# Decoder layer on eight cores: own rings for raw and high weight tiles, Z0 first, projections split, the gated MLP plain, a new job order

## Chip, cores and metric

The kernel runs on the 8 cores of one Trainium2 chip, each with its own copy of the program. The metric is the device time of the slowest core in microseconds (us), as the median of the runs. TensorE is called PE, VectorE DVE, ScalarE ACT, GpSimd POOL and SyncE SP, as in the profile.

## What is computed

One decoder layer on 512 tokens with 1024 channels, in float32. Cut to what matters:

```python
h = rms_norm(x, norm1_w)
(q, k_c, v_c, k_s, v_s, k_w, v_w, g_nsa, z, xbc, dt_raw,
 gate_a, gate_b) = split_columns(h @ w_in, IN_SIZES)
y_a = nsa_mixer(q, k_c, v_c, k_s, v_s, k_w, v_w, g_nsa, ...)   # compressed, selected and window attention
y_b = ssd_mixer(z, xbc, dt_raw, ...)                           # conv of width 4, scan over 4 chunks, gate silu(z), norm
merged = sigmoid(gate_a) * (y_a @ w_proj_a) + sigmoid(gate_b) * (y_b @ w_proj_b)
x = x + merged @ w_out
x = x + conv_glu_ffn(rms_norm(x, norm2_w), ffn_w_up, ffn_conv_w, ffn_conv_b, ffn_w_down)
```

w_in is 1024 x 9808, w_proj_a 1024 x 1024, w_proj_b 2048 x 1024, w_out 1024 x 1024, ffn_w_up 1024 x 5632, ffn_w_down 2816 x 1024.

## The kernel before

Each core writes 64 of the 512 rows of the output. It sees a window of x (512 rows, the core's own rows last), and works on M = 66 own rows (64 and two ahead of them for the convolution of the MLP). Keys, values, B and x of the state-space part are computed for all 512 rows of the window; Q, C, z, the gates and all that comes after them for own rows alone. So every core reads all weights.

The weights come in 175 **units** of up to 128 x 1024 values (512 KB, two DMAs of 256 KB, issued by SP in `load`). Units belong to blocks, and BLOCKS is their order: KC0, KC1 (inputs of the compressed keys and values), S (gates and dt), Q, KS, B0, C, B1, X00, Z0, X01, X10, Z1, X11, KW, X20 to X31, GA, GB (gates of the merge), PB0, PB1, PA0, PA1 (projections), OUT0, OUT1, U0 to U5 (up projection) and DN (down projection). STEPS cuts the units into steps, the places at which PE multiplies; jobs that are not weights (attention heads, convolution taps, transposes, state products) are put at steps by `schedule`, with a small shift for each kind on ACT (ACT_LAG) and DVE (DVE_LAG). Each engine runs its own list in that order.

A unit is multiplied in one of two ways. **Plain** (`plain`, L770): the weights as they are loaded, float32, own rows as the stationary operand; the profile counts two instructions for each product of 512 columns, four for a unit. **Split** (`three`, L740 to L742): ACT copies the raw tile to a high part in fp32r (`high`, L1070), DVE makes the low part, raw minus high (`low`, L1368), and PE sums three products, high by high, high by low, low by high; a unit of own rows takes six. The other operand is split as well (hT_hi and hT_lo, for example). Plain are Z0, Z1, GA, GB, all PB, PA and OUT units and every third unit of U and DN.

Raw tiles and split parts share one numbering modulo SLOTS = 15 (TILE_OF, HIGH_OF, OWNER): a plain unit takes one place, a split unit two. SP waits with a load until the unit that had the place is done (mm_done). ACT and DVE split a unit LEAD = 5 units (LATE_LEAD = 4 in U and DN) before PE comes to it.

At the start SP and ACT issue the four 128-row tiles of x. ACT takes their squares (L1088), DVE the reciprocal roots (`rsqrt`, 12 small steps) and scales (L1388), PE transposes (L852), ACT and DVE evict with norm1_w into hT_hi (L1095) and hT_lo (L1393), and only then comes the first product. The compression weights cw1 and cw2 (4.3 MB) are loaded ahead of Q.

PSUM has four banks g for products of units (pairs in turn, BANKS) and four banks a for jobs. In the state-space part ACT copies each product of an X or B block twice out of its bank: to xraw (L1241) and, scaled, to xcx (L1242); then DVE adds three taps from xraw to xcx (L1609).

Of the kernel before, what the change touches and what calls it, by code (L numbers as in the profile page):

```python
# [79 lines left out]
BLOCKS = ("KC0", "KC1", "S", "Q", "KS", "B0", "C", "B1", "X00", "Z0", "X01", "X10", "Z1", "X11", "KW", "X20", "X21", "X30", "X31",  # L80
# [89 lines left out]

def schedule(lag):
# [1613 lines left out]
```

## Time and profile before

| | us |
|---|---|
| runs | 612.64, 555.61, 553.54 |
| median | 555.61 |
| the profiled execution | 556.7 |
| its span, slowest core (6) | 554.9 |
| spans of the other cores | 545.9 to 554.4 |
| PE, DVE, ACT busy | 523.8, 317.2, 280.6 |

The span is from the first to the last instruction of a core. Busy times of PE are those of instructions that overlap: the start of one to the start of the next is shorter than the busy time of one. HBM was read at 178 GB/s over the span (98.48 MB). Lines L.. are those of the kernel.

### The profile page before, as it was taken

What the parts mean: (1) busy time and instruction counts of PE and PEld (TensorE: products, weight loads), DVE (VectorE), ACT (ScalarE), POOL (GpSimd) and SP (SyncE); (2) the same over time, 40 slices, a digit from 0 to 9 for tenths busy, and PEclk for the clock granted to TensorE, in tenths of its full rate; (3) what the DMA queues carried; (4) which work ended last, traced back from release to release, by engine and by line L of the source; (5) the groups of instructions that cost most, each with busy time, mean ns of one, the idle gap of its engine ahead of it and who ended that gap; (6) DMA issues with size and microseconds to landing.
All of it is one profiled execution on the core that took longest, in us unless ns stands there. A gap on an engine that the chain in (4) does not pass through costs nothing.

```text
span 554.9 us, 7168 instructions; the slowest of 8 cores (545.9 to 554.9 us)
## 1 busy us (share of the span) xinstructions
PE 523.8 (94%) x2446; PEld 333.2 (60%) x2446; DVE 317.2 (57%) x681; ACT 280.6 (51%) x498; POOL 13.5 (2%) x43
## 2 busy tenths in 40 slices
PE   0897999999999999999999999999999999989896
PEld 0784598877864884688778785454433345545342
DVE  4833873697825454864685546652411467777863
ACT  4605833546466672965336637522000357777751
POOL 2030000000000000000000000000000000000000
PEclk9998899999999999999999999999999999999999
DMA  8798720439327323220415345665688589999992
GB/s 217 163 294 283 206 99 1 117 97 281 113 76 226 118 76 115 77 76 16 139 49 175 118 152 161 208 205 190 198 276 252 163 263 321 293 322 291 305 324 98
DMA packets 65957, 99.22 MB, mean 179 GB/s; under 512 B 9048, under 2 KB 27840, under 8 KB 65922
## 3 DMA queue, kind: packets, MB, share of 16 engines
q1 hardware_dynamic: 65634, 97.72, 58.1%
q10 hardware_dynamic: 288, 1.05, 0.7%
q8 instruction: 20, 0.33, 0.2%
q14 instruction: 15, 0.12, 0.1%
HBM read 98.48 MB, written 0.26 MB: 178 GB/s over the span
## 4 chain that ended last, share of the span: by engine, by line
PE 79%; SPq 7%; ACT 4%; DMA 3%; DVE 3%; issue 2%; DVEq 0%; ACTq 0%
PE g L770 25%; PE g L740 12%; PE g L742 12%; PE g L741 12%; PE a L736 5%; SPq L663 3%; PE a L880 3%; SPq L626 3%; PE a L975 3%; DMA wraw<-in_w_in 2%; PE a L1010 2%; DMA wraw<-in_ffn_w_down 2%; ACT w_split L1070 2%; PE a L955 1%; PE a L956 1%
## 5 line engine op out<-in xcount | busy, mean ns | idle before, releaser
L1368 DVE TENSOR_TENSOR w_split<-wraw,w_split 128x1024 fp32r<-128x1024 f32 (+1 forms) x89 | 106.7, 1216 | 62.8 <-ACT w_split L1070 62.5
L1070 ACT ACTIVATE w_split<-wraw 128x1024 fp32r<-128x1024 f32 (+1 forms) x89 | 92.6, 1056 | 51.8 <-DMA wraw<-in_w_in 27.4
L740 PE MATMUL g<-hT_hi,w_split 128*128 128x512 f32 x192 | 79.2, 412 | 1.6 <-DVE hT_lo L1393 1.6
L742 PE MATMUL g<-hT_hi,w_split 128*128 128x512 f32 x192 | 75.4, 392 | 0.0
L741 PE MATMUL g<-hT_lo,w_split 128*128 128x512 f32 x192 | 74.9, 390 | 0.0
L770 PE MATMUL g<-wraw,htail 128*66 128x512 f32 x128 | 60.0, 592 | 0.0
L1609 DVE SCALAR_TENSOR_TENSOR xcx<-xraw,pcol,xcx 128x511 f32<-128x511 f32 (+2 forms) x60 | 42.8, 743 | 7.7 <-ACT xcx L1242 7.4
L1222 ACT ACTIVATE sneg<-sneg,negmx 66x512 f32<-66x512 f32 x32 | 23.1, 721 | 41.0 <-DVE negmx L1580 41.0
L740 PEld LDWEIGHTS g<-hT_hi,w_split 128*128 128x128 f32 x192 | 36.2, 188 | 10.8 <-issue 2.7
L740 PE MATMUL g<-w_split,hT_hi 128*128 128x512 f32 (+2 forms) x88 | 37.8, 429 | 4.4 <-ACT cst L1148 3.6
L741 PEld LDWEIGHTS g<-hT_lo,w_split 128*128 128x128 f32 x192 | 36.2, 188 | 7.8 <-issue 1.0
L742 PEld LDWEIGHTS g<-hT_hi,w_split 128*128 128x128 f32 x192 | 36.0, 188 | 8.0
L741 PE MATMUL g<-w_split,hT_hi 128*128 128x512 f32 (+2 forms) x88 | 35.6, 404 | 0.0
L742 PE MATMUL g<-w_split,hT_lo 128*128 128x512 f32 (+2 forms) x88 | 35.6, 404 | 0.0
L1580 DVE CUSTOM_DVE_ANT_0 sneg<-a,hbias 66x512 f32<-66x512 f32 x32 | 21.8, 682 | 14.9 <-PE a L956 8.4
L770 PE MATMUL g<-wraw,yT 128*66 128x512 f32 x64 | 29.3, 593 | 0.6 <-DVE yT L1686 0.6
L740 PE MATMUL g<-w_split,h2T_hi 128*66 128x512 f32 x60 | 28.1, 469 | 1.7 <-DVE w_split L1368 1.7
L770 PEld LDWEIGHTS g<-wraw,htail 128*66 128x66 f32 x128 | 16.5, 138 | 21.2 <-issue 19.2
L770 PE MATMUL g<-wraw,h2T 128*66 128x512 f32 x56 | 26.3, 592 | 0.0
L742 PE MATMUL g<-w_split,h2T_lo 128*66 128x512 f32 x60 | 23.7, 394 | 0.0
L741 PE MATMUL g<-w_split,h2T_hi 128*66 128x512 f32 x60 | 23.6, 393 | 0.0
L975 PEld LDWEIGHTS a<-vst,pT 128*66 128x66 f32 x256 | 19.9, 139 | 5.8 <-issue 4.0
(277 smaller groups left out, 813.0 us busy)
## 6 DMA issues: line engine op xcount, KB each, us to landing
wraw<-in_w_in SPq DMA_DIRECT2D x152, 256.0 KB, 3.5
wraw<-in_ffn_w_up SPq DMA_DIRECT2D x88, 256.0 KB, 6.7
wraw<-in_ffn_w_down SPq DMA_DIRECT2D x44, 256.0 KB, 8.8
wraw<-in_w_proj_b SPq DMA_DIRECT2D x32, 256.0 KB, 3.2
wraw<-in_w_proj_a SPq DMA_DIRECT2D x16, 256.0 KB, 3.3
wraw<-in_w_out SPq DMA_DIRECT2D x16, 256.0 KB, 4.9
cw<-in_cmp_wk SPq DMA_DIRECT2D x1, 2048.0 KB, 15.3
cw<-in_cmp_wv SPq DMA_DIRECT2D x1, 2048.0 KB, 18.0
```

What stands on the lines that cost most here:

```text
L626: sp.dma_start(to, frm).then_inc(w_loaded[TILE_OF[u] % SLOTS], 16)
L736: ins = nc.tensor.transpose(dst, src, ident[0:n, 0:n])
L740: nc.tensor.matmul(dst, lhs[0], rhs[0], start=first, stop=False)
L741: nc.tensor.matmul(dst, lhs[0], rhs[1], start=False, stop=False)
L742: return nc.tensor.matmul(dst, lhs[1], rhs[0], start=False, stop=last)
L770: ins = nc.tensor.matmul(bank[0:M, :], tail_of(name)(k)[0], w[:, kk, 512 * p:512 * (p + 1)], start=k == 0, stop=k == OWN_SRC[name][2] - 1)
L975: ins = nc.tensor.matmul(bank_p[0:M, 0:DH], pT[n % 2][:, M * j:M * (j + 1)], vst[:, j, h // R, :], start=j == 0, stop=j == NT - 1)
L1070: A.activation(w_split[:, i % SLOTS, 0:n], wraw[:, TILE_OF[u] % SLOTS, 0:n], ACT.Copy).then_inc(w_hi, 1)
L1222: A.activation(s[:, :], s[:, :], ACT.Exp, scale=-1.0, bias=negmx[n % 2][:, :], accum_out=rsum[n % 4][:, :]).then_inc(p_exp, 1)
L1368: V.tensor_tensor(w_split[:, s, 0:n], wraw[:, s, 0:n], w_split[:, HIGH_OF[u] % SLOTS, 0:n].bitcast(F32), ALU.subtract).then_inc(w_lo, 1)
L1580: V.tensor_tensor_reduce(sneg[n % 2][:, :], bank_s[0:M, :], hbias[n % 2][:, :], -1.0, 3e38, ALU.add, ALU.min, negmx[n % 2][:, :]).then_inc ...
L1609: ins = V.scalar_tensor_tensor(xcx[:, q, back:T], xraw[:, q, 0:T - back], col(0, c), xcx[:, q, back:T], ALU.mult, ALU.add)
```

## The change

- **Rings.** Raw tiles have a ring of their own, wraw, of RAWS = 10 tiles; low parts have ten places of the same number (w_low), high parts five (w_high, HIGHS = 5). From the third unit after the start of OUT0 (MORE_FROM) four more raw and low tiles join, in the space of the keys and values. The split of a unit stands four units ahead (LEAD = 4).
- **Own rows first.** The slice of x with own rows (xtl, 0.27 MB) and norm1_w are loaded first, transposed as they are and multiplied by norm1_w into htail; Z0 moves to the front and is multiplied from htail; the reciprocal root (tail_rstd) is applied where Z0 is evicted. The tiles of x come in two pairs between the units of Z0 and KC, and hT is made in two halves of 256 columns (`transposed`, h_bank). KC0 and KC1 are multiplied half by half, 256 columns at a time. cw1 and cw2 are loaded behind the third unit of Q, the small parameters between the units.
- **Split and plain.** PB, PA and OUT are split, and with them their operands yT, yaT and mT. Plain are Z0, Z1, GA, GB, all of U, and DN but for its first unit. C now comes after B1.
- **Taps from PSUM.** xraw goes; the three taps read the product's bank, and the bank is released by the third tap. xcx has two buffers. The squares for the norm of the keys (evK) and a copy of kn move from DVE to ACT.
- **Job order.** SHIFT moves single jobs by up to seven steps, the lags and the spacing of the heads (3.8 and 2.8 steps to 3.0 and 2.6) change.

At the start of PE's list, in before: a transpose of parameters, the transposes of x, then products of KC0 with 512 columns.

```order
L736 MATMUL a<-ident,prow 128x128
L852 MATMUL g<-ident,xt 128x128 x4
L852 MATMUL a<-ident,xt 128x128 x4
...
L740 MATMUL g<-hT_hi,w_split 128x512
L741 MATMUL g<-hT_lo,w_split 128x512
L742 MATMUL g<-hT_hi,w_split 128x512
```

The same place after: nrow is norm1_w, ysm the space that holds the own rows of x at that time, L931 the plain products of Z0.

```order
L880 MATMUL a<-ident,nrow 128x8
L880 MATMUL a<-ident,ysm 128x66 x8
L931 MATMUL g<-wraw,htail 66x512 x6
L912 MATMUL a<-ident,xt 128x128 x16
L931 MATMUL g<-wraw,htail 66x512 x10
L884 MATMUL g<-hT_hi,w_high 128x256
L885 MATMUL g<-hT_lo,w_high 128x256
L886 MATMUL g<-hT_hi,w_low 128x256
```

Three units of Z0 stand ahead of the transposes of the first two tiles of x, five behind them, and the products of KC0 have 256 columns.

On SP, the first loads before:

```order
L644 DMA xt<-in_x 128x1024 x2
L647 DMA prow<-in_norm_w 8x128 x2
L647 DMA prow<-in_ssm_norm_w 16x128
L647 DMA prow<-in_ffn_conv_w 44x128
L647 DMA prow<-in_ffn_conv_b 44x128
L626 DMA wraw<-in_w_in 128x2x256 x4
```

And after:

```order
L787 DMA ysm<-in_x 66x1024
L788 DMA nrow<-in_norm_w 8x128
L770 DMA wraw<-in_w_in 128x512 x4
L798 DMA xt<-in_x 128x1024 x2
L770 DMA wraw<-in_w_in 128x512 x2
L803 DMA prow<-in_ffn_conv_w 88x128
```

The tiles of x went behind own rows and two units of Z0, and all of them are now on SP's queue.

DVE in the projections, from the merge of PB (mrg from sg_b) to that of PA and the first half of x1, before:

```order
L1698 SCALAR_TENSOR_TENSOR mrg<-sg_b,g 66x512 x2
L1702 SCALAR_TENSOR_TENSOR mrg<-sg_a,g 66x512
L1706 TENSOR_TENSOR mrg<-mrg 66x512
L1702 SCALAR_TENSOR_TENSOR mrg<-sg_a,g 66x512
L1706 TENSOR_TENSOR mrg<-mrg 66x512
L1712 TENSOR_TENSOR x<-g,xtail 66x512
```

And the part of it from the second merge of PB on, after (w_low<-wraw,w_high is the split of one unit):

```order
L1884 SCALAR_TENSOR_TENSOR mrg<-sg_b,g 66x512
L1534 TENSOR_TENSOR w_low<-wraw,w_high 128x1024
L1888 SCALAR_TENSOR_TENSOR mrg<-sg_a,g 66x512
L1892 TENSOR_TENSOR mrg<-mrg 66x512
L1534 TENSOR_TENSOR w_low<-wraw,w_high 128x1024
L1868 SCALAR_TENSOR_TENSOR mT_lo<-a,mT_hi 128x264
L1534 TENSOR_TENSOR w_low<-wraw,w_high 128x1024
...
L1888 SCALAR_TENSOR_TENSOR mrg<-sg_a,g 66x512
L1892 TENSOR_TENSOR mrg<-mrg 66x512
L1534 TENSOR_TENSOR w_low_more<-wraw_more,w_high 128x1024 x2
L1868 SCALAR_TENSOR_TENSOR mT_lo<-a,mT_hi 128x264
```

Splits now stand between the merges and ahead of the second low part of mT, on which OUT0's third unit waits.

The core of the diff:

```diff
-SLOTS, LEAD, LATE_LEAD = 15, 5, 4
+RAWS, MORE, HIGHS, LEAD = 10, 4, 5, 4
...
-BLOCKS = ("KC0", "KC1", "S", "Q", "KS", "B0", "C", "B1", "X00", "Z0", "X01", "X10", "Z1", "X11", "KW", "X20", "X21", "X30", "X31",
+BLOCKS = ("Z0", "KC0", "KC1", "S", "Q", "KS", "B0", "B1", "C", "X00", "X01", "X10", "Z1", "X11", "KW", "X20", "X21", "X30", "X31",
...
-PLAIN_BLOCKS = ("Z0", "Z1", "GA", "GB", "PB0", "PB1", "PA0", "PA1", "OUT0", "OUT1")
-PLAIN = frozenset(u for u, x in enumerate(UNITS) if x[0] in PLAIN_BLOCKS or x[0][0] in "UD" and u % 3 == 0)
+CAND = [u for u, x in enumerate(UNITS) if x[0] in ("Z1", "GA", "GB") or x[0][0] in "UD" and not (x[0] == "DN" and x[1] == 0)]
+EXTRA_PLAIN = tuple(CAND)
+PLAIN = frozenset(u for u, x in enumerate(UNITS) if x[0] == "Z0") | frozenset(EXTRA_PLAIN)
...
+    ("x1T", 0): 1, ("x1T", 1): 1,
+    ("yz", 0): -1, ("yz", 1): 3, ("yz", 2): -1,
...
-SPACING = (3.8, 2.8)
+SPACING = (3.0, 2.6)
...
+            sp.dma_start(xtl, io["x"][T0:T, :]).then_inc(xl_loaded, 16)
+            sp.dma_start(nrow[:, :], io["norm1_w"].rearrange("l (b p) -> (l b) p", p=P)).then_inc(n_loaded, 16)
...
+            for u in [0, 1, 2, 3, 4, 5, kc, 6, 7, kc + 1, kc + 2, kc + 3] + list(range(kc + 4, len(UNITS))):
+                for i in {2: (0, 1), kc + 2: (2,), kc + 3: (3,)}.get(u, ()):
+                    sp.dma_start(xt[:, i, :], x_v[:, i, :]).then_inc(x_loaded[i], 16)
...
-                if u == FIRST["Q"]:
+                if u == FIRST["Q"] + 3:
...
-                i, n = HIGH_OF[u], size(u)
-                if i >= SLOTS:
-                    act.wait_ge(mm_done, OWNER[i - SLOTS] + 1)
+                i = SPLIT_UNITS.index(u)
+                if i >= HIGHS:
+                    act.wait_ge(mm_done, SPLIT_UNITS[i - HIGHS] + 1)
...
+            for h in range(2):
+                dve.wait_ge(tl_fill, h + 1)
+                V.tensor_tensor(htail[:, 4 * h:4 * h + 4, :], tiles_of(bankA[h]), over(ncol[:, 4 * h:4 * h + 4], 4, M),
+                                ALU.mult).then_inc(ht_ready, 1)
...
-                    ins = V.scalar_tensor_tensor(xcx[:, q, back:T], xraw[:, q, 0:T - back], col(0, c), xcx[:, q, back:T],
-                                                 ALU.mult, ALU.add)
+                    y = xc(name)[:, q, back:T]
+                    ins = V.scalar_tensor_tensor(y, bank_of(blk, q % 2)[:, 0:T - back], col(0, c), y, ALU.mult, ALU.add)
                     if back == 3:
-                        ins.then_inc(conv_done, 1)
+                        ins.then_inc(g_rel[BANKS[blk][q % 2]], 1)
...
+                elif kind in ("yaT", "mT"):
+                    t, k = (yaTs if kind == "yaT" else mTs), 4 * ev[1]
+                    wait_hi(dve, ev)
+                    V.scalar_tensor_tensor(t[1][:, k:k + 4, :], tiles_of(job_bank(ev)), 1.0 if kind == "yaT" else 0.5,
+                                           t[0][:, k:k + 4, :].bitcast(F32), ALU.mult, ALU.subtract).then_inc(released(ev), 1)
```

## Rows read from the trace of the kernel before

**Rows 1.** The page: PE's busy time, granted clock and traffic in 40 slices.
```profile
PE 523.8 (94%) x2446; PEld 333.2 (60%) x2446; DVE 317.2 (57%) x681; ACT 280.6 (51%) x498; POOL 13.5 (2%) x43
...
PEclk9998899999999999999999999999999999999999
...
GB/s 217 163 294 283 206 99 1 117 97 281 113 76 226 118 76 115 77 76 16 139 49 175 118 152 161 208 205 190 198 276 252 163 263 321 293 322 291 305 324 98
```
**Rows 2.** Windows by stage: length, each engine's busy time (instructions), PEclk, DMA share, GB/s.
```profile
0.00:21.30 21.30, 6.32 (x34) 5.45 (x34) 12.37 (x38) 9.48 (x16) 3.80 (x19) 1.00 0.79 207
21.30:68.80 47.50, 42.94 (x175) 29.59 (x176) 26.37 (x35) 25.01 (x42) 4.70 (x16) 0.93 0.85 244
68.80:378.30 309.50, 307.02 (x1617) 223.06 (x1617) 185.72 (x445) 166.02 (x298) 4.98 (x8) 1.00 0.41 124
378.30:443.00 64.70, 64.08 (x227) 24.52 (x224) 17.68 (x44) 10.63 (x21) 0.00 (x0) 1.00 0.69 217
443.00:550.30 107.30, 103.39 (x401) 50.58 (x399) 73.82 (x121) 69.44 (x123) 0.00 (x0) 1.00 0.92 284
```
**Rows 3.** PE's waits from 0 to 69 us: total, times, longest.
```profile
PE a L736 <- DMA prow<-in_ffn_conv_b: 12.3, 1, 12.3
PE g L740 <- ACT cst L1148: 3.6, 1, 3.6
```
**Rows 4.** PE's waits from 443 to 555 us.
```profile
PE g L740 <- DVE w_split L1368: 3.2, 2, 1.7
```
**Rows 5.** The chain that ended last: start, length, instructions.
```profile
70.45 7.58 PE a L880 x32
...
144.64 0.47 PE a L975 x8
...
409.64 0.25 PE a L736 x4
409.89 15.45 PE g L770 x36
...
446.43 1.72 PE g L770 x4
...
450.92 1.72 PE g L770 x4
```
**Rows 6.** Groups by form: shapes, count, busy, mean ns, idle before.
```profile
L1368 DVE TENSOR_TENSOR w_split<-wraw,w_split 128x1024 fp32r<-128x1024 f32 x88 | 106.0, 1220 | 62.8 <-ACT w_split L1070 62.5
L1070 ACT ACTIVATE w_split<-wraw 128x1024 fp32r<-128x1024 f32 x88 | 91.9, 1059 | 51.8 <-DMA wraw<-in_w_in 27.4 <-DMA wraw<-in_ffn_w_down 11.0 <-DMA wraw<-in_ffn_w_up 9.5
...
L740 PEld LDWEIGHTS g<-hT_hi,w_split 128*128 128x128 f32 x192 | 36.2, 188 | 10.8 <-issue 2.7 <-DVE w_split L1368 0.3
...
L1609 DVE SCALAR_TENSOR_TENSOR xcx<-xraw,pcol,xcx 128x511 f32<-128x511 f32 x20 | 14.9, 744 | 7.4 <-ACT xcx L1242 7.4
...
L1241 ACT ACTIVATE xraw<-g 128x512 f32<-128x512 f32 x20 | 11.9, 595 | 17.6 <-PE a L736 9.6 <-PE g L742 7.9
...
L1536 DVE SCALAR_TENSOR_TENSOR kll<-a,pcol,khh 128x512 fp32r<-128x512 f32 x8 | 6.0, 746 | 0.8 <-ACT khh L1205 0.7
```
**Rows 7.** Groups of DVE from 378 to 443 us.
```profile
L1690 DVE TENSOR_TENSOR h2T_lo<-h2T,h2T_hi 128x264 fp32r<-128x264 f32 x1 | 0.4, 432 | 0.5 <-ACT h2T_hi L1295 0.5
```
**Rows 8.** Timeline: squares, root and scaling of x, and PE's first product of KS.
```profile
11.55 1.06 ACT L1088 ACTIVATE sqj<-xt 128x1024 f32<-128x1024 f32 x1 [1.03 <-DMA xt<-in_x]
...
10.61 0.17 DVE L1350 TENSOR_SCALAR newton<-stat 128x2 f32<-128x2 f32 x1 [6.29 <-ACT sqj L1088]
...
12.98 1.42 DVE L1388 TENSOR_SCALAR xt<-xt,rstd 128x1024 f32<-128x1024 f32 x2
...
68.81 0.48 PE L740 MATMUL g<-w_split,hT_hi 128*128 128x512 f32 x1
```
**Rows 9.** Windows: the same columns, first 10 us and a full queue.
```profile
0.00:10.00 10.00, 0.00 (x0) 0.00 (x0) 3.03 (x6) 3.28 (x5) 3.80 (x19) 1.00 0.79 190
...
30.00:35.00 5.00, 5.00 (x24) 4.11 (x23) 2.19 (x8) 0.00 (x0) 2.08 (x8) 1.00 1.02 296
```

More of the change, by code:

```diff
@@ L146 @@
 for _u, _x in enumerate(UNITS):
-    if _x[0] not in KV_COL:
+    if _x[0] in ("KC0", "KC1"):
+        if _x[0] == "KC0" and _x[1] == 0:
+            STEPS += [(_u + 2 * b + i, 4 * half + t) for half in range(2) for b in range(2) for i in range(2) for t in range(4)]
+    elif _x[0] not in KV_COL:
         STEPS += [(_u, t) for t in range(4 if _x[0] in WIN_COL else 1)]
@@ L175, in at @@
     def at(step, *jobs):
-        side.setdefault(step, []).extend(jobs)
+        for job in jobs:
+            side.setdefault(step + SHIFT.get(job, 0), []).append(job)
     def knorm(step, br, half):
@@ L181, in knorm @@
         at(step + 2, ("kn", br, half))
+    kc = STEPS.index((FIRST["KC0"], 0))
+    at(2, ("square", 0), ("square", 1), ("rstd", 0), ("scale", 0))
+    at(4, ("hT", 0))
+    at(6, ("early", FIRST["KC0"]))
+    at(kc, ("early", FIRST["KC0"] + 1))
+    at(kc + 3, ("square", 2))
+    at(kc + 4, ("early", FIRST["KC1"]))
+    at(kc + 6, ("square", 3), ("rstd", 1))
+    at(kc + 7, ("early", FIRST["KC1"] + 1))
+    at(kc + 8, ("scale", 1))
+    at(kc + 14, ("hT", 1))
+    at(kc + 16, ("early", FIRST["S"]))
+    at(kc + 20, ("masks",))
+    at(end("KC0"), ("params",), ("whole",))
     at(end("KC0") + 1, ("stack", 0))
@@ L248, in schedule @@
         at(f + 21, ("yd", g))
-    attention(end("KS") + 12, SPACING[0], 0)
+    attention(end("KS") + 11, SPACING[0], 0)
     at(end("KS") + 5, ("bias",))
@@ L433, in program @@
         spt = [sb(f"spt{i}", [P, NT, SH], c=early) for i in range(5)]
+        prow = sb("prow", [P, 3, P], c=early)
         early.close()
         middle = ExitStack()
-        xraw = sb("xraw", [P, 4, T], c=middle)
-        xcx = sb("xcx", [P, 4, T], c=middle)
+        xcx_ = [sb(f"xcx{i}", [P, 4, T], c=middle) for i in range(2)]
         xd2 = sb("xd2", [P, 3, T], c=middle)
@@ new lines, in _ @@
+            sp.dma_start(xtl, io["x"][T0:T, :]).then_inc(xl_loaded, 16)
+            sp.dma_start(nrow[:, :], io["norm1_w"].rearrange("l (b p) -> (l b) p", p=P)).then_inc(n_loaded, 16)
+            kc = FIRST["KC0"]
+            small = [(prow[r0:r0 + n, slot, :], src) for slot in (1, 0, 2) for r0, src, n in PARAMS[slot]]
+            for half in range(2):
+                c = slice(DH * half, DH * (half + 1))
+                small += [(prow[QG:QG + 1, 0, c], io["nsa_q_gain"]), (prow[KG:KG + 3, 0, c], io["nsa_k_gain"][0])]
@@ L790, in products @@
                     return
+                n0, n1 = 0, T
+                if name in ("KC0", "KC1"):
+                    n0, n1 = 256 * (t // 4), 256 * (t // 4 + 1)
                 if name in WIN_COL:
-                    parts, kks = (t % 2,), range(2 * (t // 2), 2 * (t // 2) + 2)
+                    parts, kks = (t % 2,), range(2 * (t // 2 % 2), 2 * (t // 2 % 2) + 2)
                 else:
@@ L981, in _ @@
                     pe.wait_ge(xc_ready, SILU.index(("B", 1)) + 1)
-                    transposes([(bank[:, P * g:P * (g + 1)], xcx[:, g, P * c:P * (c + 1)]) for g in range(G)]
+                    transposes([(bank[:, P * g:P * (g + 1)], xc("B")[:, g, P * c:P * (c + 1)]) for g in range(G)]
                                ).then_inc(t_fill, 1)
```

507 lines of the change are left out of this document (311 added, 196 removed), and 18 rows, old and new, of the table SHIFT.

## The prediction

> **What bounds the kernel now.** I read the page first. TensorE (PE) is busy in 94% of the span, at a granted clock of 9 tenths or more in all but two of 40 slices, which are those from 42 to 69 us [rows 1]. So the time is the sum of PE's instructions plus the few places where PE waits or runs at its lower level. The table by stage [rows 2] says where these are: 21.3 us before the first product with 6.3 us of work in them, then 47.5 us with 42.9 busy at a mean clock of 0.93, then 309.5 us in which PE is idle for 2.5 us in all, then the projections (64.7 us, 0.6 idle) and the up and down projections (107.3 us, 3.9 idle). The waits confirm it: in the first 69 us the first transpose waits 12.3 us and one product 3.6 us [rows 3]; after 443 us two products wait 3.2 us for a split on VectorE [rows 4]. Loads run at 309 GB/s only near the end (mean of slices 34 to 39), and at 124 GB/s in the middle stage [rows 1, 2]. An edit thus pays if it takes work from PE, or fills the first 69 us.
>
> **Prices.** The chain of waits gives start-to-start times, which the busy times of overlapping matmuls do not. 36 plain instructions take 15.45 us, 0.429 each; a plain product of 512 columns is two, and a plain unit (1024 columns) four, 1.72 us. Between the plain units at 446.43 and 450.92 lie 4.49 us, so the two split units between them take 2.77, 1.385 each. Four transposes of own rows take 0.25 [rows 5]. One split costs ScalarE 1.06 us and VectorE 1.22, or about 1.17 where several follow each other [rows 6]. So a unit that turns from plain to split takes 0.335 us from PE and gives 2.2 us to the other two; the other way PE pays 0.335.
>
> **Up and down projections.** Of 66 units 22 are plain before; after, 65 are, and only k 0 of DN is split. PE's work before is 22 x 1.72 + 44 x 1.385 + 11 x 0.25 = 101.5 us; the stage took 107.3, so 5.8 us were waits and restarts. After: 65 x 1.72 + 1.4 + 2.75 = 115.9 us. Does anything else still add to it? A unit is 524 KB; at 309 GB/s it lands every 1.70 us, and PE now takes one every 1.76 with its transposes. With ten raw tiles, and fourteen from the third unit of OUT0 on, loads stay ahead, and no split stands before a product. So the old waits go and PE alone is the bound: 115.9 - 107.3 = +8.6 us. At 270 GB/s a unit would land every 1.94 us and PE would gain 0.18 on each, 12 us over the stage, less than the 19 us that a lead of eleven units is worth; so I give the loads no price, and 1 us in the range.
>
> **PB, PA, OUT.** 32 units turn from plain to split: -32 x 0.335 = -10.7 us on PE. VectorE had 17.7 us of work in this stage, of it 3.6 for three splits of U units that go away [rows 2, 6]. It now gets 28 splits within the stage (four are made under GB) at 1.17 = 32.8, and 8 low parts of yT, yaT and mT at 0.43 = 3.5 [rows 7]: 14.1 + 32.8 + 3.5 = 50.4 us in a stage that has 64.7 - 10.7 = 54. That is 93% of an engine that must also wait for ScalarE and PE at each step. Two places have no slack: yT 3, behind yd, yz, the square, a reciprocal root of 12 small steps and four splits, about 11 us against 7 steps (9.7 us) on PE; and mT 1, behind a merge, an addition, two splits and its own two parts, 4.5 us against two steps (2.8). I take 4 us of new PE waits for both, 0 and 10 as ends. Stage: -6.7 us.
>
> **The middle.** The same products, with Z0 gone (that is counted in the front). The copies to xraw go: 20 x 0.6 = 12 us of ScalarE [rows 6]; the squares of evK move from VectorE to it. Both engines are busy for 60% of this stage or less [rows 2], 63% of it without Z0, so neither pays on PE. The taps now read PSUM: the row with an SBUF source takes 0.744 us, the nearest with a PSUM source (kll) 0.746 [rows 6], so 60 x 0.002 = 0.1 us, hidden. But a bank is now free only after the third tap and not after ScalarE's reads. For X00, X10 and X20 this falls in the last steps before the bank's next user, by the table. Also, with five high tiles and a lead of four, the split of unit u + 4 may start only when unit u - 1 is done, so ScalarE's whole queue (exponentials of the attention, evictions) goes in step with PE. Before, a high part waited for a tile some 7 units back. I take +1.5 us net for the stage, -2.5 (all its idle time gone) and +12 (0.3 us at each of 40 split units) as ends. Beside this stands a rule: the Trainium skill ("VectorE: DVE Perf Modes", the errata section) gives a VectorE operation 62 cycles more with a PSUM than with an SBUF source. By that page, as an estimate, 60 taps would cost 3.9 us more of VectorE; the two rows above differ by 2 ns, and the sum would stay as it is by either, unless the banks are late.
>
> **The front.** Before, at 68.8 us PE had done KC0, KC1, S and Q and begins KS [rows 8]. After, it does Z0 too, 8 x 1.72 = 13.8 us which the middle no longer has. When does it reach KS? By loads: the slice of x 0.27 MB, Z0 4.19, x 2.10, KC 2.10, S 0.33, Q 4.19, the compression weights 4.33 (now behind the third unit of Q) and small ones 0.25: 17.8 MB. The trace's first 10 us bring 1.9 MB, and a full queue moves 296 GB/s [rows 9]; I take 286, for the small loads between: 15.9 / 0.286 = 56, so Q's last unit lands at about 66 us, is split by 68.3 and used by 69.7. By PE: own rows land at about 5 us, are transposed, and the first plain product runs near 7 (before it was the first product at 21.3). The clock is at its lower level at first. The third unit of Z0 is queued behind x 0 and x 1, and PE then has the 16 transposes of these before it: x 1 lands at 11.7 us (2.4 MB), then a square and its read (1.5 with the wait), a root of 2.4, two scalings (1.4) [rows 8] give about 17, transposes to 18.9. Five units of Z0 to 27.5, as they land. The first halves of KC wait for their last tile (8.7 MB, 34.6 us, split by 37) and end near 39.8. The second halves need x 3 (32.7 us) through the same chain and start near 42.5. They now are 192 products of 256 columns in place of 96 of 512. No row has this. One of 512 takes 0.227 with all 128 weights (2.77 / 12 with 66). Half is 0.114; the one row with 256 moving columns (L880, plain, x32 in 7.58 us, 0.237 [rows 5]) exceeds half a plain one by 0.022. The other end is the weight load's own 0.188 [rows 6], if it can't run under so short a product. I take 0.12, near the first end: 23.0 us for 21.8 before, with ends 22 and 36. So the second halves end at 54, S at 59.5, Q at 70.6. Both ways give 70 to 71; with 70.8 the front gains 13.8 + 68.8 - 70.8 = 11.8 us. Ends 4 (loads at 250 GB/s, or PE at its lower level for another 7 us) and 14.
>
> **The sum.** 554.9 - 11.8 + 1.5 - 6.7 + 8.6 = 546.5 us; the end (last product at 550.3, output) stays. The program took 1.8 us more than its span (556.7), and 1.1 more than the median shown (555.6), so the median should be 546.5 + 1.8 - 1.1 = 547.2: **547 us**, 1.5% less than before. About 2% is what a measurement of this kernel can tell from no change, so below 544.5 counts as faster and above 566.7 as slower.
>
> **Rivals.** (a) *PE stays dense everywhere.* The projections keep up (-10.7), the middle loses its 2.5 us, the front gains 13.6: 554.9 - 13.6 - 2.5 - 10.7 + 8.6 + 0.7 = 537. For it: PE hides nearly all there is today; against: 93% of VectorE in the projections. (b) *The loads are the front.* PE starts Z0 early, but what it needs for KS comes at the same rate with 4.2 MB more ahead; at 250 GB/s the front gives 4, not 11.8: 555, no change. For it: the first 21.3 us ran at 207 GB/s [rows 2], with small loads issued in them; against: 296 once big ones are queued. (c) *Short products are paced by their weight loads*, the one that ends slower than before: in KC0 and KC1, 192 x (0.188 - 0.12) = +13 us, PE being the later of the two there: 560. It decides from 0.165 us a product on (8.6 / 192 over 0.12). Against it: 64-column products with 66 weights go at 0.06 each in the chain (x8 in 0.47 [rows 5]), a third of the 0.188 of one load, so loads do run under short products. (d) *Step by step.* ScalarE tied to PE makes attention late in the middle: +12 instead of 1.5: 557.5. (e) The change doesn't start PE earlier, as Z0 needs its own rows, ncol and const tiles: then only the transposes' wait moves; 559. I hold this unlikely, the whole slice being 0.27 MB at the head of the queue.
>
> **Chances.** Forecast 0.52 (541 to 552), (a) 0.20, (b) 0.10, (c) 0.07, (d) 0.09, (e) 0.02. Faster by over 2%: (a) and a fifth of the forecast, 0.30. Slower by over 2%: a part of (c), (d) and (e) where two meet, 0.06. Same: 0.64. The range that leaves out 2 in 10 reaches into (a) and (c): 536 to 560.
>
> **What would show it.** First product before 9 us, Z0 done near 27, KS begun near 71 with loads at 280 GB/s or more till then; 256-column products 0.12 apart; PE waits for yT_lo and mT_lo of some us together, with VectorE over 90% busy in the projections; U and DN in about 116 us without a wait, loads near 300 GB/s. It is wrong if KS begins after 76 or before 67, if KC's products are over 0.15 apart, or if PE's idle time between KS and PB is above 6 us.

## The result and the profile after

The changed kernel takes 555.3 us (median of 20 runs, 554.1 the lowest), the kernel before 553.5 beside it (20 runs, 552.3 the lowest): a ratio of 1.0036, with a 95% interval of 1.0024 to 1.0048. So the change makes the kernel slower by 0.4%. 547 was predicted, 8.4 us less than the 555.6 from which it was reckoned. In some executions of any kernel the cores of one die run at a lower clock and take longer; they are left out of every ratio, and so are cores 6 and 7 of one profile below. The profiled execution spans 553.0 us on its slowest core, core 1 (550.3 to 553.0 over the eight), against 554.9 on core 6 before (545.9 to 554.9).

The page of the changed kernel, same parts as [rows 1]:

```profile
PE 528.5 (96%) x2529; PEld 333.6 (60%) x2529; DVE 307.2 (56%) x693; ACT 271.5 (49%) x492; POOL 18.5 (3%) x43
...
PEclk9999999999999999999999999999999999999999
...
GB/s 213 292 240 286 299 299 39 9 145 87 126 131 42 74 80 224 105 49 39 115 76 77 76 40 154 210 208 199 269 291 329 306 319 315 312 306 315 315 166 19
```

The windows by stage on core 1, columns as in [rows 2]: up to the first product, up to KS, up to PB0, the projections, U and DN.

```profile
0.00:8.14 8.14, 1.31 (x10) 1.13 (x10) 4.87 (x16) 2.71 (x5) 3.79 (x19) 1.00 0.66 151
8.14:76.45 68.31, 61.08 (x337) 41.93 (x338) 39.18 (x80) 37.54 (x64) 9.71 (x16) 1.00 0.97 284
76.45:377.10 300.65, 298.74 (x1605) 220.58 (x1604) 188.96 (x449) 165.62 (x297) 4.98 (x8) 1.00 0.36 106
377.10:432.30 55.20, 51.21 (x268) 30.36 (x267) 45.62 (x71) 34.18 (x42) 0.00 (x0) 1.00 0.89 278
432.30:548.50 116.20, 116.15 (x314) 39.58 (x314) 27.31 (x79) 31.42 (x84) 0.00 (x0) 1.00 0.87 271
```

| term, us | predicted | measured, slowest cores | how |
|---|---|---|---|
| front (KS later, Z0's 13.8 in it) | -11.8 | -6.2 | 13.8 + 68.8 - 76.45 |
| middle (comp1 to PB0) | +1.5 | +5.0 | 297.9, for 308.0 - 13.8 - 1.4 |
| projections (PB0 to U0) | -6.7 | -9.3 | 55.2 for 64.5 |
| U and DN | +8.6 | +8.7 | 116.2 for 107.5 |
| sum, with 0.1 of the end | -8.4 | -1.9 | 553.0 for 554.9 |

(comp1 is the first product with the compression weights; it now stands one step of KS later, so one step, 1.4 us, less lies in the middle.) PE's waits up to 80 us, which answer to [rows 3]:

```profile
PE a L880 <- DMA nrow<-in_norm_w: 5.1, 1, 5.1
PE g L931 <- DMA wraw<-in_w_in: 3.4, 2, 1.7
PE g L884 <- DVE w_low L1534: 2.3, 2, 1.9
PE a L912 <- DVE xt L1573: 1.6, 1, 1.6
PE g L884 <- ACT zs L1446: 1.4, 1, 1.4
```

zs is where ScalarE puts Z0's product when it empties its banks; till then the first products of KC1 have no bank. The marks of the front in PE's timeline (start, length): first product of Z0, the first of KC and two later ones, the second transposes, the first product behind them, S, Q and KS.

```profile
8.14 1.12 PE L931 MATMUL g<-wraw,htail 128*66 128x512 f32 x1 [1.75 <-DMA wraw<-in_w_in]
...
28.92 0.68 PE L884 MATMUL g<-hT_hi,w_high 128*128 128x256 f32 x1
...
29.56 0.28 PE L886 MATMUL g<-hT_hi,w_low 128*128 128x256 f32 x1
29.68 0.28 PE L884 MATMUL g<-hT_hi,w_high 128*128 128x256 f32 x1
...
42.45 0.71 PE L912 MATMUL a<-ident,xt 128*128 128x128 f32 x5
...
44.23 0.36 PE L884 MATMUL g<-hT_hi,w_high 128*128 128x256 f32 x1
...
56.02 0.40 PE L884 MATMUL a<-hT_hi,w_high 128*80 128x512 f32 x1
...
62.05 0.42 PE L884 MATMUL g<-w_high,hT_hi 128*66 128x512 f32 x1 [0.30 <-PE a L886]
...
76.45 0.39 PE L884 MATMUL g<-w_high,hT_hi 128*128 128x512 f32 x1
```

Products of 256 columns follow each other in 0.12 us, as assumed. PE's waits behind 377 us, beside [rows 4]: 3.6 us in the projections, then 0.3 before the first product of U and none after it.

```profile
PE a L880 <- DVE mrg L1892: 1.2, 2, 1.0
PE a L880 <- DVE ysm L1850: 1.0, 1, 1.0
PE g L884 <- DVE mT_lo L1868: 0.8, 1, 0.8
PE g L884 <- DVE mrg L1884: 0.6, 1, 0.6
PE g L931 <- DVE h2T_lo L1876: 0.3, 1, 0.3
```

**What the stage borders hide.** The middle waits less than before (1.8 us shown, 2.5 of idle time before) and yet takes 5 us more than its work should. Part of it only crossed a border. PE's groups by form in the projections (count, busy us, mean ns), in the kernel before:

```profile
L1010 PE MATMUL a<-xd,Bt 128*128 128x512 f32 x6 | 2.7, 592 | 0.0
L975 PE MATMUL a<-vst,pT 128*66 128x64 f32 x32 | 2.6, 222 | 0.0
L736 PE MATMUL a<-ident,ysm 66*128 66x66 f32 x12 | 1.2, 226 | 0.0
...
L736 PE MATMUL a<-ident,sneg 66*128 66x66 f32 x8 | 0.8, 225 | 0.0
...
L955 PE MATMUL a<-khh,qs 128*66 128x512 f32 x1 | 0.8, 798 | 0.0
...
L956 PE MATMUL a<-kll,qs 128*66 128x512 f32 x1 | 0.4, 394 | 0.0
```

The same groups in the changed kernel, where the scores have none:

```profile
L1131 PE MATMUL a<-vst,pT 128*66 128x64 f32 x24 | 1.9, 222 | 0.0
...
L1166 PE MATMUL a<-xd,Bt 128*128 128x512 f32 x2 | 1.0, 592 | 0.0
...
L880 PE MATMUL a<-ident,ysm 66*128 66x66 f32 x8 | 0.8, 229 | 1.0 <-DVE ysm L1850 1.0
...
L880 PE MATMUL a<-ident,sneg 66*128 66x66 f32 x4 | 0.4, 226 | 0.0
```

Two fp32 products of st (four instructions), eight small products, eight transposes and the scores of one head stood behind PB0's first product before, and stand ahead of it now: 4 x 0.43 + 0.5 + 0.5 + 0.5 = 3.2 us. Like for like the middle is at +1.8 and the projections at -6.1, near what was predicted. The sum of the two is what counts.

**What the waits hide.** The rest is in the products themselves. The two rows of PE's timeline below stand at the start and right behind the end of an unbroken run of 24 split products of 128 columns by 512, in the kernel before:

```profile
190.26 0.40 PE L740 MATMUL g<-hT_hi,w_split 128*128 128x512 f32 x1
...
195.72 0.40 PE L975 MATMUL a<-vst,pT 128*66 128x64 f32 x4
```

And of one of 72 in the changed kernel:

```profile
101.67 0.50 PE L884 MATMUL g<-w_high,hT_hi 128*128 128x512 f32 x1
...
118.56 0.38 PE L880 MATMUL a<-ident,kn 128*128 128x128 f32 x2
```

5.46 us for 24 are 0.2275 each, 16.89 for 72 are 0.2346. Over all such neighbours from 30 to 420 us the mean start to start is 0.2291 to 0.2292 before and 0.2329 to 0.2330 after, on each of the eight cores; products with 66 columns of own rows take some 0.231 in both. The modelled end of a product (0.40 us) covers this, and no view of waits shows it. One difference of the two builds touches just these: hT_hi lies at byte 71552 of a partition before (a multiple of 64) and at 76896 after (32 over one). Of the 5344 bytes more ahead of it, yT's second part takes 4224, a multiple of 64; the odd 32 come from three small tiles, yw, ncol and tail_rstd.

### The profile page after: what moved, and what is told of

Same layout as the page of the kernel before. It is cut to its first block, busy times and chain, and to the rows that moved or that the text cites. A ratio compares the mean times of both kernels' runs of the same rounds, so it can differ in the third digit from the quotient of the medians.

```text
span 553.0 us, 7414 instructions; the slowest of 8 cores (550.3 to 553.0 us)
## 1 busy us (share of the span) xinstructions
PE 528.5 (96%) x2529; PEld 333.6 (60%) x2529; DVE 307.2 (56%) x693; ACT 271.5 (49%) x492; POOL 18.5 (3%) x43
## 4 chain that ended last, share of the span: by engine, by line
PE 81%; DVE 6%; SPq 5%; DMA 4%; ACT 2%; issue 2%; DVEq 0%; ACTq 0%
PE g L931 29%; PE g L884 11%; PE g L885 11%; PE g L886 11%; PE a L880 5%; PE a L1131 3%; PE a L1037 3%; SPq L807 3%; DVE w_low L1534 2%; SPq L770 2%; PE a L1166 2%; DMA xt<-in_x 2%; DMA wraw<-in_w_in 2%; PE a L1112 1%; PE a L1113 1%
## 5 line engine op out<-in xcount | busy, mean ns | idle before, releaser
L1534 DVE TENSOR_TENSOR w_low<-wraw,w_high 128x1024 fp32r<-128x1024 f32 (+1 forms) x74 | 88.9, 1214 | 38.6 <-ACT w_high L1226 37.8
L1226 ACT ACTIVATE w_high<-wraw 128x1024 fp32r<-128x1024 f32 (+1 forms) x74 | 77.5, 1053 | 42.4 <-PE g L886 27.8
L884 PE MATMUL g<-hT_hi,w_high 128*128 128x512 f32 (+1 forms) x224 | 84.9, 379 | 1.4 <-ACT zs L1446 1.4
L885 PE MATMUL g<-hT_lo,w_high 128*128 128x512 f32 (+1 forms) x224 | 81.1, 362 | 0.0
L886 PE MATMUL g<-hT_hi,w_low 128*128 128x512 f32 (+1 forms) x224 | 81.0, 362 | 0.0
L931 PE MATMUL g<-wraw,htail 128*66 128x512 f32 x128 | 60.7, 610 | 3.4 <-DMA wraw<-in_w_in 3.4
L931 PE MATMUL g<-wraw,h2T 128*66 128x512 f32 x128 | 56.6, 592 | 0.3 <-DVE h2T_lo L1876 0.3
L884 PEld LDWEIGHTS g<-hT_hi,w_high 128*128 128x128 f32 x224 | 42.2, 189 | 9.4 <-DVE w_low L1534 1.6
L1777 DVE SCALAR_TENSOR_TENSOR xcx<-g,pcol,xcx 128x511 f32<-128x511 f32 (+2 forms) x60 | 43.9, 742 | 5.9 <-ACT xcx L1403 5.2
L886 PEld LDWEIGHTS g<-hT_hi,w_low 128*128 128x128 f32 x224 | 42.1, 188 | 7.2
L885 PEld LDWEIGHTS g<-hT_lo,w_high 128*128 128x128 f32 x224 | 42.2, 189 | 6.3 <-issue 0.5
L884 PE MATMUL g<-w_high,hT_hi 128*128 128x512 f32 (+2 forms) x88 | 36.6, 416 | 2.6 <-DVE w_low L1534 2.3
L931 PEld LDWEIGHTS g<-wraw,h2T 128*66 128x66 f32 x128 | 17.0, 138 | 33.4 <-issue 33.4
L931 PEld LDWEIGHTS g<-wraw,htail 128*66 128x66 f32 x128 | 17.2, 142 | 31.8 <-issue 25.2
L931 PE MATMUL g<-wraw,aT 128*66 128x512 f32 x60 | 26.2, 592 | 0.0
## 6 DMA issues: line engine op xcount, KB each, us to landing
wraw_more<-in_ffn_w_up SPq DMA_DIRECT2D x24, 256.0 KB, 10.7
```

The costliest lines, as they stand in the source:

```text
L884: nc.tensor.matmul(dst, lhs[0], rhs[0], start=first, stop=False)
L885: nc.tensor.matmul(dst, lhs[0], rhs[1], start=False, stop=False)
L886: return nc.tensor.matmul(dst, lhs[1], rhs[0], start=False, stop=last)
L931: ins = nc.tensor.matmul(bank[0:M, :], tail_of(name)(k)[0], w[:, kk, 512 * p:512 * (p + 1)], start=k == 0, stop=k == OWN_SRC[name][2] - 1)
L1226: A.activation(high_of(u), raw_of(u), ACT.Copy).then_inc(w_hi, 1)
L1534: V.tensor_tensor(low_of(u), raw_of(u), high_of(u).bitcast(F32), ALU.subtract).then_inc(w_lo, 1)
```

## The experiments

**Same kernel, same chip: is the pace the chip's?** c_before is the kernel before, c_after the changed one, without an edit.

> The kernel before, unchanged, profiled beside the others. Its split products of 128 weight columns and 512 moving ones follow each other in 0.2286 to 0.231 us in the first trace of before, in 0.232 to 0.2335 in that of after. If the placement of hT sets this (in SBUF hT_hi lies at byte 71552 before, a multiple of 64, and at 76896 after, which is 32 over one), this run shows 0.229 to 0.230 again. If the difference is one of the chip or of the hour, it shows some other number, near that of the other runs of this call. Middle (first product of comp1 to first product of PB0): 308 us.

Middle 308.0 us on cores 0 to 5, products at 0.2290 to 0.2292 us. It is the kernel's pace and not the chip's.

> The changed kernel, unchanged, beside the others on their chip: 555.3 us, middle 297.9 us on every core, KS begun at 73.7 to 76.5, 0.233 us a product of 128 rows.

556.1 us, ratio 1.0046 (1.0030 to 1.0062), middle 297.9 on all eight cores; KS began at 73.1 to 79.5, wider than in the first trace.

**Placement of hT**, both ways: h_align on the changed kernel, before_shift on the kernel before. Each puts 32 bytes ahead of hT and 32 behind it, so that of all else only the tiles of U and DN that later take hT's space move against the multiples of 64.

```
+        sb("gap0", [P, 8])
         early = ExitStack()
         hT = [sb("hT_hi", [P, KD, T], F32R, early), ...
...
         sb("h_space", [P, 2 * KD * T])
+        sb("gap1", [P, 8])
```

> The changed kernel with 32 bytes left free ahead of hT and 32 behind it, so that hT lies on a multiple of 64 bytes again; nothing else is moved against such multiples. Theory (placement): 660 products of the middle and 24 of S at 0.229 instead of 0.233, 2.6 us, and as much again on jobs that read nothing of hT is not expected; the middle takes 295 us instead of 297.9, the whole 2.5 to 3.5 us less than the changed kernel (ratio to before 0.998). Rival (the taps that read PSUM, or the denser work of VectorE, hold PE up by a little at each product): no change, 0.233, 297.9 us, ratio 1.0036. Rival (chip): 0.233 in the kernel before too.

> The kernel before with the same two gaps of 32 bytes, which there move hT off a multiple of 64 bytes. Theory (placement): products with 128 rows of hT at 0.233 us instead of 0.229, the middle 308.0 + 2.5 = 310.5 us on the cores of an undisturbed die. Rival (the gap helped the changed kernel for another reason): 308.0 us.

h_align: 552.8 us (551.9 to 553.5); the middle is 295.4 to 295.6 on all cores, 2.4 less, and products with 128 rows of hT take 0.2283 to 0.2286. before_shift (one run, 555.3 us, beside 553.6 for the kernel before): 310.1 on all cores, 2.1 more, products at 0.2330 to 0.2331. The same run of 72 products in h_align:

```profile
99.77 0.50 PE L886 MATMUL g<-w_high,hT_hi 128*128 128x512 f32 x1
...
116.23 0.38 PE L882 MATMUL a<-ident,kn 128*128 128x128 f32 x2
```

And the one of 24 in before_shift:

```profile
189.24 0.40 PE L742 MATMUL g<-hT_hi,w_split 128*128 128x512 f32 x1
...
194.84 0.34 PE L977 MATMUL a<-vst,pT 128*66 128x64 f32 x3
```

16.46 us against 16.89, and 5.60 against 5.46. The placement is the cause, in either kernel; taps that read PSUM and the chip are not. h_align ran once more, as the base of two others (h_align2):

> The changed kernel with hT on a multiple of 64 bytes once more, as the base of the next two on their chip: 552.8 us, KS begun on the eight cores between 73.1 and 79.5, one or two of them late, and the slowest core of a run being one of these.

553.8 us, ratio to before 0.9969 (0.9952 to 0.9986). This alone puts the changed kernel on the other side of before, if by 0.3%.

**Every third unit of U and DN plain again.**

```
-CAND = [u ... if x[0] in ("Z1", "GA", "GB") or x[0][0] in "UD" and not (x[0] == "DN" and x[1] == 0)]
+CAND = [u ... if x[0] in ("Z1", "GA", "GB") or x[0][0] in "UD" and u % 3 == 0]
```

> The changed kernel with only every third unit of U and DN plain, as before; all else as changed. Theory (PE alone bounds this stage, and with fourteen raw tiles loads stay ahead): PE's work is 101.5 us in place of 116.2, loads of 66 units less a lead of 14 are 27 MB and need 88 us at 309 GB/s, VectorE has 44 splits of 1.17 = 51 us and 27 us of other work; the stage takes 102 to 106 us and the kernel 10 to 14 us less than the changed one, ratio to before 0.98. Rival (loads or splits bind it as before): 107 us, 9 us less, ratio 0.987. Second rival (loads fall behind without the plain units' slower pace, at 271 GB/s as in the changed kernel's stage): 34.6 MB less the lead, 100 us, no wait till the end, then 3 to 6 us more: 108 to 111.

546.95 us (546.3 to 547.8), 8.4 less than the changed kernel's 555.3 (9.2 less than the 556.1 of c_after). That is nearer to the rival's 9 than to the theory's 10 to 14. On core 2 the stage goes from 434.4 us to a last product that ends at 539.9: 105.5 us for 116.2. A window of this stage, u_third's core 2:

```profile
434.40:532.00 97.60, 95.19 (x374) 47.05 (x375) 72.24 (x118) 68.05 (x124) 0.00 (x0) 1.00 1.01 316
```

The same part in the changed kernel, core 1:

```profile
434.00:532.00 98.00, 98.00 (x273) 33.87 (x272) 26.82 (x78) 31.42 (x84) 0.00 (x0) 1.00 1.00 313
```

PE is done sooner though the queues move no more: the loads were full in both, but with PE faster the stage ends with fewer tiles in hand. With every third unit plain PE is idle for 2.4 of the 97.6 us, with nearly all plain for none of 98: so the stage's +8.7 us are the step from what waits and loads allow (105.3 to 107.1 us on the eight cores) up to what PE needs for plain tiles (116.2). Of the gain up to 2 us are lost again in the projections, which take 55.2 to 57.3 us by core; VectorE now has splits of U in them.

**PB, PA and OUT plain.**

```
-PLAIN = frozenset(u for u, x in enumerate(UNITS) if x[0] == "Z0") | frozenset(EXTRA_PLAIN)
+PLAIN = frozenset(u for u, x in enumerate(UNITS) if x[0] == "Z0" or x[0][:2] in ("PB", "PA", "OU")) | ...
```

> The changed kernel with PB, PA and OUT on plain tiles: one fp32 product on the high part of y, ya and m read as fp32 in place of the three of split parts. The low parts of these three are made and not used, so the output lacks them. Theory (the stage's gain of 9.5 us is the price of 32 units, 0.335 each, less what still waits): the stage PB to U takes 55.2 + 10.7 less up to 3.9 of waits = 62 to 66 us, the kernel 7 to 11 us more than the changed one, ratio to before 1.017. Rival (the gain came from the new order of jobs there, not from the splits): 55 to 58 us, ratio 1.004 to 1.008.

This kernel uses the high parts of y, ya and m alone, so their low parts are missing from its output. The stage takes 60.5 to 60.6 us on all cores, without a wait, against 55.2: 5.3 us more, the kernel 561.6, 6.3 more. That is below the 62 to 66 us of the first theory and above the 55 to 58 of the rival. The splits are worth 5.3 and not 10.7, since 3.6 us of waits come with them and 1.8 are not shown as waits. Plain at 60.5, with the 3.2 us that moved, makes 63.7 against 64.5 before: the new order alone gave the stage under 1 us.

**The front.** Five runs ask what sets it. The first moves a job on VectorE alone:

```
-    at(end("KC1") + 1, ("stack", 1))
+    at(end("KC1") + 1 + (3 if lag is DVE_LAG else 0), ("stack", 1))
```

> The changed kernel with VectorE's two additions of the compression's second input (cst_1 and cst + position, 2 x 1.23 us) placed three low parts later, behind the one that the sixth unit of Q waits for. In the changed kernel PE waits 1.9 us there and KS begins at 76.45 on core 1. Theory (two operations stand in the queue ahead of the split): the wait goes, nothing else is late by then, KS begins at 74 to 74.6, comp1 as much earlier. Rival (the loads set Q's pace: a unit of Q takes PE 1.385 us and lands every 1.7 to 1.8): the wait is found again at the seventh and eighth unit, KS begins at 75.5 or later.

In the changed kernel two additions stand ahead of the low part of Q's sixth unit, as VectorE's timeline has it:

```profile
66.84 1.23 DVE L1534 TENSOR_TENSOR w_low<-wraw,w_high 128x1024 fp32r<-128x1024 f32 x1 [0.86 <-ACT w_high L1226]
67.98 2.48 DVE L1644 TENSOR_TENSOR cst<-cst,pcol 128x1024 f32<-128x1024 f32 x2
70.38 2.35 DVE L1534 TENSOR_TENSOR w_low<-wraw,w_high 128x1024 fp32r<-128x1024 f32 x2
```

Moved behind it (one run, 556.3 us), KS begins at 74.9 to 76.7, no earlier. The waits in Q are gone; core 0 waits 1.9 us and core 6 0.9 before KS's first product instead, the other six 0.3 at most. The wait comes back as the rival has it, though one unit later than it says.

cw_late loads the compression weights behind Q, cw_less only the key half of them, which it uses for the values too, so its compressed values are not those of the layer:

```
-                if u == FIRST["Q"] + 3:
+                if u == FIRST["KS"]:
```
```
-                    for t, name in zip(cw1 + cw2, ("cmp_wk1", "cmp_wv1", "cmp_wk2", "cmp_wv2")):
+                    for t, name in ((cw1[0], "cmp_wk1"), (cw2[0], "cmp_wk2")):
```

> The changed kernel with the compression weights (4.33 MB) loaded behind the last unit of Q instead of ahead of its fourth. Theory (in the front the loads bind: 17.8 MB stand ahead of KS's first product and the queue is full): Q's last five units land some 9 to 14 us earlier, PE does S and Q without a wait, KS begins at 74 (56.0 + 5.6 + 11.1 + 1.1), and comp1, two steps on, then waits for the weights: all that is ahead of them has to be moved in either case, so they land at 75 to 80, PE gains 0 to 2.4 us to comp1's end. Rival (Q's waits come from the order on VectorE alone): Q's waits stay near 2.3 us and KS begins at 76.

> The changed kernel with only the key half of the compression weights loaded (2.16 MB fewer ahead of KS) and used for both halves, so the compressed values are made with the key's weights. Theory (from S on the loads set the pace of the front, a unit of Q landing when ScalarE asks for it): the last five units of Q land 7 us earlier, no wait in Q, KS begins 12.3 us after Q's first product instead of 11.7 to 14.4 (median 12.4), at 73.5 to 74.5 on all cores, so about 1 us is gained and the spread between cores shrinks; all ahead of Q stays (first product of S at 55.4 to 57.5), since those loads stand ahead of the compression weights. Rival (the loads hold up nothing): no change at all, spread 73.7 to 76.5.

Neither theory on cw_late held: KS began at 76.7 to 83.9 and its one run took 564.0 us. Two windows of its core 4 show why:

```profile
50.00:55.00 5.00, 5.00 (x45) 5.00 (x44) 4.54 (x13) 2.30 (x4) 2.01 (x3) 1.00 0.36 107
55.00:60.00 5.00, 5.00 (x44) 5.00 (x44) 1.49 (x3) 4.63 (x10) 4.21 (x11) 1.00 0.43 111
```

From 50 to 60 us the loads run at 107 to 111 GB/s, where core 1 of the changed kernel has 276 to 299: SyncE waits 7.8 us for a raw tile that KC's second half still reads, all ten being full. In the changed kernel the 4.33 MB of compression weights, which need no raw tile, fill this gap. Then they stand ahead of KS's tiles, and PE waits 6.0 us. With cw_less Q takes 11.69 us on all eight cores, without a wait; in the changed kernel 11.7 to 14.4 (c_after: seven cores 11.7, core 7 14.9). But KS still began at 73.4 to 77.1, its median 75.3 against 74.9 and 76.1 in the two traces of the changed kernel, though Q's last tile landed at 59.6 to 63.2 us instead of 67.0 to 75.0. So its theory (73.5 to 74.5 on all cores, a smaller spread) missed too. The spread comes from ahead of Q. From its second transposes to KS PE works without a gap but for 0.3 us, as on core 7:

```profile
45.80:77.09 31.29, 30.99 (x195) 24.01 (x194) 23.62 (x34) 24.69 (x44) 9.71 (x16) 1.00 0.82 242
```

This stretch takes 31.2 to 31.3 us on all eight cores of cw_less, and 31.2 to 31.4 on seven of c_after. There KS begins when PE comes to the second transposes and 31.3 us more have passed, and no load has a part in it.

zs_early and zs_align take PE's wait for Z0's banks away, the second on top of h_align:

```
-    ("evZ", 0): 6, ("evZ", 1): 1,
+    ("evZ", 0): 1, ("evZ", 1): 1,
```

> The changed kernel with the eviction of Z0 (two silus, 1.24 us, on ScalarE) five steps earlier, behind the first high part of KC0. PE waits 1.4 us for it at 36.5. Theory (a wait that hides another): PE then waits for the second unit of KC1, whose low part came at 39.5, and for x's second half, scaled at 40.8; the second transposes begin at 41 to 42 instead of 42.45, the first product of S at 55 to 55.6 instead of 56.0. Rival (this wait is the front's own): all 1.4 us are gained, 54.6.

> h_align with the eviction of Z0 five steps earlier on ScalarE, ahead of the two squares of x's second half, which wait for their loads. Theory (ScalarE's order ties a bank's release to the load of x 3: PE waits 1.4 to 3.5 us for zs, and after such a wait the granted clock is below 1 for a while, which costs as much again): no core waits for zs, the second transposes begin at 41.5 to 43.5 instead of 41.9 to 46.9, the granted clock from 35 to 45 us is above 0.9 on more cores, and the slowest core gains 1 to 3 us: 550.5 to 552. Rival (loads: the wait for zs is found again at the next low part and in Q): the same 552.8, spread as before.

zs_early took 558.0 us in its one run: no core waits for zs, but S begins at 55.4 to 57.2, so the 1.4 us are not gained, and one core begins KS at 79.7. zs_align: 553.4 us, ratio to before 0.9972 (0.9953 to 0.9991), its base 0.9969. PE's waits from 28 to 80 us in the base, on core 1:

```profile
PE g L886 <- ACT zs L1448: 3.1, 1, 3.1
PE g L886 <- DVE w_low L1536: 0.7, 1, 0.7
```

And in zs_align, on core 5:

```profile
PE g L886 <- DVE w_low L1536: 2.6, 2, 1.9
```

The wait comes back as one for a low part, whose raw tile has just landed. The granted clock stays at 1.00 from 35 to 45 us on seven cores, on four in the base, yet the second transposes begin at 42.3 to 45.1 (median 43.3) for 41.2 to 45.6 (43.2), and KS's median start is 76.2 for 75.9. The rival holds. Up to the second transposes it is the loads of KC and x that set the pace; behind them PE needs its 31.3 us, and Q's loads add up to 2.1 us on a core (up to 4.1 in the base).

**The edits together.**

> The changed kernel with hT on a multiple of 64 bytes and every third unit of U and DN plain, the rest split: the two edits touch different stages, so they add up: 546.95 less 2.5 = 544.4 us; middle 295.5 us. If U and DN are bound by the loads (312 GB/s there with the mixed plan), the 2.5 us stay too, as the loads of that stage start with the stage's first free tiles, which come earlier by as much.

> The changed kernel with hT on a multiple of 64 bytes and every second unit of U and DN plain. PE's work in U and DN is 33 x 1.72 + 33 x 1.385 + 2.8 = 105.3 us, against 101.5 with every third; the loads, full at 312 GB/s with every third, need the same. Theory (with every third plain the loads bind the stage, at 110 us): the same time as with every third, 545 us, and fewer waits. Rival (PE and its waits for splits bind): 3.8 us more, 549.

> The three edits together (hT on a multiple of 64 bytes, every third unit of U and DN plain, Z0's eviction five steps earlier): 545.2 less what zs_align gains on h_align2, 543 to 545, ratio to before 0.981 to 0.985.

best1 (hT placed, every third of U and DN plain): 545.2 us (544.4 to 545.7). best2 (every second plain): 545.9, ratio 0.9855 (0.9827 to 0.9883). best3 (best1 and the earlier eviction): 546.1, ratio 0.9840 (0.9808 to 0.9872). All three are some 1.5% under the kernel before and within 1 us of each other; best3 was expected at 543 to 545, so the earlier eviction gave nothing here either. Half of the units plain costs PE 3.8 us more than a third by the sum of its products, and the stage takes 105.9 to 107.9 us for 105.1 to 107.2. With a third, PE is idle for 1.3 to 4.4 us of it, most of that for utok, which ScalarE makes, and the loads run at 311 to 316 GB/s to 532 us. With half, PE is idle for 1.5 us at most, on best2's core 0 for nothing:

```profile
432.30:538.56 106.26, 106.25 (x378) 47.64 (x378) 62.27 (x109) 60.98 (x116) 0.00 (x0) 1.00 0.94 293
```

The stage's last tile lands 4.5 to 6.8 us before PE's last product in best1, 4.5 to 7.8 in best2 and 13.4 to 15.3 in the changed kernel. So with half of the units plain PE's own work has come up to the limit that the loads set with a third, and in the changed kernel it alone is the limit. best2's theory, that half costs no more than a third, held, but as the two limits lie close together and not as the loads alone bind.

## Why the prediction was wrong

**The front, -11.8, was mis-sized: -6.2 on the slowest cores.** Two steps failed. First, its start: 68.8 was read on the one core that was slowest before. KS began there at 60.9 to 69.1 over the cores, median 65.9; after, at 73.7 to 76.5, median 74.9. On the median core the front gives 4.8 us, and the core that was first before (60.9) loses half a us. Second, its end: 76.45 on core 1 for 70.8, past the 76 that the prediction itself names as a sign of being wrong. KC began 1.4 us late, at 28.9, and its first halves ended at 42.45, not 39.8. Their last tile landed at 36.1 us for the 34.6 assumed, and its low part was made at 39.5 for 37, as the root of x's second half stood ahead of it on VectorE. The 16 transposes come behind that, so the second halves start at 44.2 for 42.5. They take 0.3 more than assumed, S and the change of bank behind it 0.5, and Q 3.3: 2.3 of waits for low parts, 0.6 for the five transposes of dt and small restarts. Without these waits, PE takes 31.3 us from the second transposes to KS, where the prediction has 28.1 from 42.5 to 70.6. The mean rate of 286 GB/s was right (284 from 8 to 76 us), but on core 1 Q's last tile landed at 70.1, not 66: the rate falls to 195 GB/s between 35 and 40 us, after SyncE had to wait for raw tiles that PE still read. "The loads are the front" is right up to the second transposes alone; cw_less took 2.16 MB away behind them and KS came no earlier. Rival (b), with 4 us for the front and 555 in all, came nearest in both numbers, but its reason, 250 GB/s, was wrong, so that is luck.

**The middle, +1.5: +1.8 like for like, but by another sum.** The placement of hT gives 2.4 (h_align), everything else about -0.6. ScalarE's lock-step with PE showed as one wait of 1.5 us for pT. As for the PSUM source, the taps, 744 ns from SBUF [rows 6], now take 742:

```profile
L1777 DVE SCALAR_TENSOR_TENSOR xcx<-g,pcol,xcx 128x511 f32<-128x511 f32 (+2 forms) x60 | 43.9, 742 | 5.9 <-ACT xcx L1403 5.2
```

The Trainium skill ("VectorE: DVE Perf Modes", the errata section) gives a PSUM source 62 cycles more than an SBUF source; these two rows do not show it. Two more things were wrong: the border of the stages was taken as fixed while the order table moved 3.2 us of jobs over it, and the pace of a product was taken as the same in both kernels.

**The projections, -6.7: -6.1 like for like.** The waits are 3.6 us where 4 were taken, for the y and m chains that were named. The price of the splits was less right than this sum: proj_plain puts them at 5.3 us with their waits, where 10.7 less 4 makes 6.7. VectorE is busy for 83% of the stage, not 93%.

**U and DN, +8.6: +8.7**, one wait of 0.3 us at its start, loads at 313 GB/s up to 532 us. This term was right, and it is the change's cost: u_third takes 8.4 us of the time back.

**Rivals.** (c) fell: 0.12 us a short product. (e) fell: the first product is at 8.1 us. (d) showed as that one wait. (a) fell in the front. Forecast and measurement are both "no change" by 2%, and 555.3 lies inside the range of 536 to 560. The sign was wrong: gains and costs nearly cancel, the front had about half its size, and the middle took 2.4 us for the placement that no term had.

**Still open.** In c_after x's last tile lands at 34.1 to 36.9 us, and PE comes to the second transposes at 41.9 to 46.9. On the three cores whose granted clock stayed at 1.00 from 35 to 45 us that is 41.9 to 43.3, on the other five 44.5 to 46.9. What makes one core's loads later than another's was not found, nor what makes the clock fall on some cores only. S's narrow rows (192 and 128 bytes) are issued there; whether they are the cause was not tried.

## What to carry to other kernels

Read a term that is set by loads on all cores before summing it: the slowest core before is not the one that the change leaves slowest. When a stage takes longer and shows no wait, count its instructions on both sides of its borders, then time an unbroken run of equal ones; under 2% of each of 660 products was 2.4 us, and a gap of 32 bytes gave it back. A stage in which the loads are full has room for work on an idle engine: choose the mix so that PE just keeps up with the loads, and spend nothing beyond it. And when taking one wait away gains nothing, find the next limit before calling it the loads: a run that loads less tells them apart from PE's own work.

## What was not expected of the hardware

A split product of 128 columns by 512 takes 0.229 us when hT starts on a multiple of 64 bytes in SBUF and 0.233 when it starts 32 bytes off, whether hT is the moving or the stationary operand, in two kernels and on all cores. (Products of 256 columns don't show it: KC's second half from its transposes to S took 13.57 us off, 13.68 on the multiple.) And where PE had waited 1.4 and then 3.5 us in the front, its granted clock stayed low once it worked again; c_after's core 2:

```profile
35.00:40.00 5.00, 1.50 (x9) 1.33 (x8) 2.83 (x11) 4.16 (x6) 0.00 (x0) 0.72 0.56 113
40.00:45.00 5.00, 5.00 (x29) 5.00 (x29) 3.63 (x7) 0.77 (x2) 0.00 (x0) 0.60 1.00 260
```

29 products instead of the 45 that the same core has from 45 to 50 us at a clock of 1.00. A mean of 0.60 says that most of the stretch ran at the lower of the two levels, 1.2 GHz, and the rest at 2.4 GHz. As an estimate this wait of 3.5 us cost 2 us more, (1 - 0.60) x 5. The length of the wait alone does not tell: cores 4 and 6 of the same run waited 2.3 and 2.4 us for zs and kept 1.00, core 0 waited 2.0 and had 0.82 and 0.84 in the same two stretches. But with the wait for zs gone, in zs_early, all eight cores kept 1.00 from 35 to 45 us.
